# The first projection of an eight-core encoder: own tile in plain fp32, its splits moved behind it

**Profiler page.** The page is one execution under the profiler, slowest core; times in us unless marked ns, Lnnn a source line. Parts: engine busy times, 40 slices in busy tenths (PEclk is TensorE's granted clock), DMA queues, the critical chain, the costliest instruction groups (busy, mean ns, idle before and its releaser), DMA issues.

```text
span 489.0 us, 6693 instructions; the slowest of 8 cores (487.9 to 489.0 us)
## 1 busy us (share of the span) xinstructions
PE 460.5 (94%) x2218; PEld 363.8 (74%) x2218; DVE 366.9 (75%) x368; ACT 305.9 (63%) x379; POOL 18.2 (4%) x35
## 2 busy tenths in 40 slices
PE   1799999999999999999999999999996999999994
PEld 1588888888899899897788888854456566877772
DVE  2879665755487677967999988515987767999993
ACT  3654368533433546829977776427837586999962
POOL 0007100000000000000000000000210000000001
PEclk9999999999999999999999999999997799999998
DMA  8999079420099644599999999999999999999901
GB/s 231 329 335 322 3 218 320 151 87 0 9 306 334 233 153 170 184 300 342 348 342 347 344 345 308 338 347 340 294 312 314 316 319 338 338 287 352 332 9 21
DMA packets 17953, 126.18 MB, mean 258 GB/s; under 512 B 1984, under 2 KB 2112, under 8 KB 3072
## 3 DMA queue, kind: packets, MB, share of 16 engines
q1 hardware_dynamic: 17920, 125.76, 77.9%
HBM read 125.49 MB, written 0.26 MB: 257 GB/s over the span
## 4 chain that ended last, share of the span: by engine, by line
PE 72%; issue 11%; DVE 7%; ACT 6%; DMA 3%; SPq 0%; DVEq 0%; ACTq 0%
PE ps L1300 17%; PE ps L1302 16%; PE ps L1301 16%; PE ps L1614 4%; ACT wH L523 4%; DMA raw<-weights 3%; PE ps L1453 2%; PE ps L1306 2%; PE ps L1307 2%; PE ps L1699 2%; PE ps L1409 1%; PE ps L1320 1%; DVE lo_more L864 1%; DVE rows_dve L1148 1%; DVE wL L864 1%
## 5 line engine op out<-in xcount | busy, mean ns | idle before, releaser
L864 DVE TENSOR_TENSOR wL<-raw,wH 128x2048 fp32r<-128x2048 f32 x68 | 154.6, 2288 | 15.4 <-ACT wH L523 10.5
L523 ACT ACTIVATE wH<-raw 128x2048 fp32r<-128x2048 f32 x68 | 129.8, 1916 | 27.2 <-PE ps L1302 14.8
L864 DVE TENSOR_TENSOR lo_more<-raw_more,wH 128x2048 fp32r<-128x2048 f32 x32 | 73.0, 2285 | 6.9 <-ACT wH L523 6.9
L523 ACT ACTIVATE wH<-raw_more 128x2048 fp32r<-128x2048 f32 x32 | 61.1, 1914 | 2.4 <-PE ps L1302 2.4
L1300 PE MATMUL ps<-wH,hnH 128*128 128x512 f32 x96 | 38.3, 399 | 0.1
L1301 PE MATMUL ps<-wH,hnL 128*128 128x512 f32 x96 | 37.4, 390 | 0.0
L1300 PE MATMUL ps<-wH,hfH 128*128 128x512 f32 x88 | 35.4, 402 | 0.4 <-DVE lo_more L864 0.3
L1306 PE MATMUL ps<-wH,hf 128*128 128x512 f32 x84 | 34.4, 410 | 0.8 <-DVE hf L896 0.2
L1301 PE MATMUL ps<-wH,hfL 128*128 128x512 f32 x88 | 34.4, 391 | 0.0
L1614 PE MATMUL ps<-raw,hn 128*128 128x512 f32 x72 | 32.0, 594 | 0.0
L1302 PE MATMUL ps<-wL,hnH 128*128 128x512 f32 x80 | 31.2, 390 | 0.0
(11 more groups left out here) (288 smaller groups left out, 970.6 us busy)
## 6 DMA issues: line engine op xcount, KB each, us to landing
raw<-weights SPq DMA_DIRECT2D x79, 1024.0 KB, 13.2
raw_more<-weights SPq DMA_DIRECT2D x35, 1024.0 KB, 11.7
bias_rows<-rows SPq DMA_DIRECT2D x2, 1024.0 KB, 14.4
xrow<-xw SPq DMA_DIRECT2D x3, 512.0 KB, 13.6
mrow<-mem SPq DMA_DIRECT2D x1, 1024.0 KB, 21.7
x<-xw SPq DMA_DIRECT2D x1, 512.0 KB, 3.4
fin_row<-rows SPq DMA_DIRECT2D x1, 512.0 KB, 13.5
out<-res SPq DMA_DIRECT2D x1, 256.0 KB, 2.9
```

The source lines that it names most:

```text
L523: A(wH[:, i % HI, :], raw_slots[SLOT[n]], ACT.Copy).then_inc(hi_ready, 1)
L864: V.tensor_tensor(lo_slots[SLOT[n]], raw_slots[SLOT[n]], wH[:, i % HI, :].bitcast(F32), ALU.subtract).then_inc(lo_ready, 1)
```

**Timings so far.**

| what | before |
|---|---|
| median of 3 runs | 491.36 us (490.82 to 510.89) |
| profiled execution, its time | 490.51 us |
| its span, slowest core | 489.0 us (cores 487.9 to 489.0) |
| TensorE matmul busy | 460.5 us (94%) |
| VectorE, ScalarE busy | 366.9 us (75%), 305.9 us (63%) |
| share of PE in the chain that ended last | 72% |

**Reference program.**

```python
def rmsnorm(x, g):
    xf = x.astype(F32)
    y = xf * lax.rsqrt(jnp.mean(xf * xf, axis=-1, keepdims=True) + EPS)
    return (y * g.astype(F32)).astype(x.dtype)
...
    mem_n = rmsnorm(mem, mem_norm_g)
    for layer in range(DEPTH):
        hn = rmsnorm(x, norm_mix_g[layer])
        if mixer == 0:
            proj = hn @ a_w_in[j] + a_b_in[j]
            m_out = hgrn2_mixer(proj[..., :-X_WIDTH], lb_all[layer], a_onorm_g[j])
...
    q, fz, i, g = jnp.split(h, 4, axis=-1)
    v = i.astype(F32)
```

**Change tried.** The own tile's first column half is no longer three fp32r products per row block but one fp32 product, from the raw chunk and from the unsplit normed rows (kept in a new buffer, `hn0`). `lo` of chunks 0 and 1, which overwrites the raw chunk, waits for these products (`own_done`, `v_acc`). For tiles 1 to 3 the products with `hnH` come first, over both chunks and with both parts of the weights, then the next tile's transposes, then the products with `hnL`. Twelve products of the identity with itself run on TensorE before the first tile is there. The orders on ScalarE and VectorE change with this: `norm_hi(0)` stands ahead of `hi(0)`, `root(1)` ahead of `hi(1)`, `lo(0)` behind `scale(1)`, `norm_gain(1)` ahead of `lo(1)`, `lo(2)` behind `norm_lo(3)`. The table of bounds moves behind the second half's values, and the bias rows are fetched ahead of the memory rows.

```diff
+WARM_UP = 12
...
+        hn0 = place("hn0", [P, KT, P], at=at_f)
...
+        own_done = sem("own_done")
...
-            to = hn1[:, 4 * (g % 2):4 * (g % 2) + 4, :] if g // 2 == MIX1 else xg[:, g % 2, :].rearrange("p (k t) -> p k t", t=P)
+            to = (hn0, hn1)[g // 2 == MIX1][:, 4 * (g % 2):4 * (g % 2) + 4, :] if g // 2 in (MAIN, MIX1) else xg[:, g % 2, :].rearrange("p (k t) -> p k t", t=P)
...
             square(0)
             root(0)
+            norm_hi(0)
             hi(0)
-            norm_hi(0)
             square(1)
+            root(1)
             hi(1)
-            root(1)
+            norm_hi(1)
             square(2)
             root(2)
-            norm_hi(1)
...
             def lo(n):
                 i = PLACE[n]
                 dve.wait_ge(hi_ready, i + 1)
+                if n == FIRST["i"]:
+                    dve.wait_ge(own_done, 1)
+                if n == FIRST["i"] + 1:
+                    dve.wait_ge(v_acc, 1)
...
             norm_gain(0)
-            norm_lo(0, (0,))
-            lo(0)
-            norm_lo(0, (1,))
+            norm_lo(0)
             mean(1)
             scale(1)
+            lo(0)
+            norm_gain(1)
             lo(1)
             mean(2)
-            norm_gain(1)
             scale(2)
             norm_lo(1)
             mean(3)
-            scale(3)
             norm_gain(2)
             norm_lo(2)
-            lo(2)
+            scale(3)
             norm_gain(3)
             norm_lo(3)
+            lo(2)
             ahead(FIRST["i"])
...
-            bounds()
             for t in range(TILES):
                 value(1, t)
...
+            bounds()
...
-            def first_rows(c):
+            def own_rows(c, first, last):
 
                 n = FIRST["i"] + c
...
+                pe.wait_ge(n_gain, c + 1)
+                pe.wait_ge(landed[SLOT[n]], 16)
+                for kk in range(first, last):
+                    k = 4 * c + kk
+                    ins = mm(ps[:, 0, :], hn0[:, k, :], raw_slots[SLOT[n]][:, kk * BLK:(kk + 1) * BLK], start=(k == 0), stop=(k == KT - 1))
+                if last == 4:
+                    ins.then_inc(v_acc if c else own_done, 1)
+
+            def prior_rows(t):
+
+                wide = lambda k: part(FIRST["i"] + k // 4, k % 4)
+                for k in range(KT):
+                    if k % 4 == 0:
+                        pe.wait_ge(n_hi, 2 * t + k // 4 + 1)
+                        pe.wait_ge(hi_ready, PLACE[FIRST["i"] + k // 4] + 1)
+                    mm(ps[:, t, :], hnH[:, t, k, :], wide(k)[0], start=(k == 0), stop=False)
+                for k in range(KT):
+                    if k % 4 == 0:
+                        pe.wait_ge(lo_ready, PLACE[FIRST["i"] + k // 4] + 1)
+                    mm(ps[:, t, :], hnH[:, t, k, :], wide(k)[1], start=False, stop=False)
+                if t < TILES - 1:
+                    turn(t + 1)
+                for k in range(KT):
+                    if k % 4 == 0:
+                        pe.wait_ge(n_lo, 2 * t + k // 4 + 1)
+                    ins = mm(ps[:, t, :], hnL[:, t, k, :], wide(k)[0], start=False, stop=(k == KT - 1))
...
             pe.wait_ge(consts, 1)
+            for i in range(WARM_UP):
+                mm(ps[:, 0, 0:P], ident[:, :], ident[:, :], start=True, stop=True)
             turn(0)
-            first_rows(0)
+            own_rows(0, 0, 4)
+            own_rows(1, 0, 2)
             turn(1)
-            first_rows(1)
-            turn(2)
+            own_rows(1, 2, 4)
             for t in range(1, TILES):
-                pe.wait_ge(n_lo, 2 * t + 2)
-                for c in range(2):
-                    value_rows(0, t, c)
-                if t < 2:
-                    turn(t + 2)
+                prior_rows(t)
```

More of the change, by code:

```diff
@@ L439, in _ @@
                 if n == 4:
+                    sp.dma_start(bias_rows[:, :], rows_in[0:1, 0:2 * D].partition_broadcast(P)[:, 0, :]).then_inc(in_rows, 16)
                     sp.dma_start(mrow[:, :, :], mem.rearrange("t p d -> p t d")).then_inc(in_mem, 16)
-                    sp.dma_start(bias_rows[:, :], rows_in[0:1, 0:2 * D].partition_broadcast(P)[:, 0, :]).then_inc(in_rows, 16)
                 if n == FIRST["gu0"] + 4:
@@ L606, in _ @@
             ahead(FIRST["i"] + 2)
+            norm_hi(4)
+            norm_hi(5)
             act.wait_ge(lb_shift, 1)
             A(sm(LB, 0, NLB * NH), sm(LB, 0, NLB * NH), ACT.Exp).then_inc(lb_exp, 1)
-            norm_hi(4)
-            norm_hi(5)
             ahead(FIRST["i"] + 3)
@@ L882, in norm_gain @@
                     dve.wait_ge(n_tr, g + 1)
-                    if g >= 2 and u != MIX1:
+                    if g >= 4 and u != MIX1:
                         dve.wait_ge(n_hi, split_before(u, half) - 1)
@@ new lines, in prior_rows @@
+            def prior_rows(t):
[15 more added lines that the diff above has]
+                    ins = mm(ps[:, t, :], hnL[:, t, k, :], wide(k)[0], start=False, stop=(k == KT - 1))
+                    if t == TILES - 1 and k % 4 == 3:
+                        ins.then_inc(chunk_done, 1)
+                if t < TILES - 1:
```

**Estimate beforehand.** The prediction took TensorE, running without a gap from about 24.6 us, as the bound: 3.7 us gained in the first stage, about 1 us lost waiting for the first value, about 3 us left; 488.3 us, range 486.5 to 490.5.

**Effect.** New time over old: 1.0056, so slower.

The changed kernel takes 494.12 us (median of 5 runs, lowest 493.45) against 491.00 us before: the ratio is 1.0056, with a 95% interval of 1.0036 to 1.0076, so it is slower by about 2.7 us. The time of its profiled execution is 494.12 us, its span 492.6 us (cores 489.0 to 492.6) against 489.0 us. Some executions of most kernels were disturbed (507 us and more); the ratios and the medians from here on leave those out, and by such medians the changed kernel takes 493.77 us and the one before 490.95 us.

A forecast was written before the change was run, and what follows sets the result against it.

The forecast's parts named there:

- within 2%: Whole kernel: time within 2% of before, chance 0.96; faster by over 2% 0.02, slower by over 2% 0.02.
- later stages are bound by TensorE ... so they shift along: After the first stage: bound by TensorE and by chunks its progress frees, later stages keep the gain of about 3 us.
- 16 x 0.23 = 3.7 us gained: First stage: at 24.5 us TensorE would have 56 of the three tiles' 72 products left, gaining 3.7 us.
- the wait for the first value: Second half's start: first value near 39.3 us, its bank wanted near 38.3, so TensorE waits about 1 us.
- The size of the fp32 product: Own tile: 24 products become 8 of fp32, at no more than 0.48 us each.
- tile 1's 16 upper products: First stage: 16 products run while VectorE splits chunk 1 and scales tile 2, leaving 56 of 72 at 24.5 us.
- chunk 1 landed no earlier: First stage: chunk 1, landing at 15.79 us before, lands no earlier after the change.
- The way named as the strongest to no gain: VectorE holds each prior tile another microsecond and the value wait doubles, ending at 491.5 us; no chance given.

**Why the prediction was wrong.**

The prediction, 488.3 us with 486.5 to 490.5 as its range, had TensorE 3.7 us ahead in its list of matmuls after the first stage (the first column half of the values), 1 us of that given back at once, and the rest carried to the end. The measured time was 494.12 us. Two things make up the miss of 5.8 us: a loss of about 2.7 us for which the sum had no term, and a gain of about 3 us that didn't reach the slowest core. The 0.96 on "within 2%" came true all the same, but without merit: a gain of 0.6% was forecast and a loss of 0.6% measured.

- **The main cause, and the step that failed first: "later stages are bound by TensorE ... so they shift along".** The diff also moved the small table of bounds on VectorE (3.9 us with the wait for its exponential) to a place between the last value and the split of the third query chunk, which TensorE needs at once. The prediction's sum had no term for that. TensorE waited there for 2.13 us (from the matmul that began at 70.79 us to 73.31 us on core 6), and on four of eight cores the granted clock fell to 1.2 GHz behind the wait: six matmuls at 0.43 us in place of 0.23, and slower transposes, about 1.5 us more. The kernel before with this move alone took 494.23 and 494.42 us, slower by a ratio of 1.0070 (1.0045 to 1.0094); the changed kernel with only the bounds moved on, to a place where VectorE was idle, took 491.14 us, 1.0000 (0.9988 to 1.0011) of the kernel before. So the place of the bounds accounts for the whole loss.
- **The old place isn't free either.** With the bounds put back where they were and all else changed, the kernel took 493.56 us: TensorE then waited 2.0 us at the transposes of the second memory tile (rows that the cross-attention reads). VectorE had lost the time that made that place harmless: on core 0 it wrote the first value at 39.61 us, where before it was 38.00, since it idled 2.72 us for the fourth tile's transposes with the third chunk's split queued behind them. With that split put ahead again the first value came at 37.84 us and the kernel took 492.26 us.
- **The gain: "16 x 0.23 = 3.7 us gained" went in three parts of about 1.2 us on core 6.** First, the 16 products with tile 1's upper part were done at 25.7 us there, not at 24.5. Second, the lower ones began only at 26.93 us, behind a wait of 0.43 us and the transposes of tile 2. The sum left these transposes out: in the kernel before, they began at 23.47 us and so were nearly over at 24.5. Third, the second column half began at 41.86 us, where the 56 products left (12.9 us) and tile 3's transposes (0.8 us) would have ended near 40.6; 0.64 us of that was the wait for the first value. The order on VectorE is behind a part of this: with the third chunk's split put ahead (and the bounds in their old place) the first memory tile's transposes began 1.80 us earlier than before the change as the mean of eight cores, against 0.63 to 1.19 us in the five kernels with this first stage and without that order, from one execution each. Whether those 1.80 us would reach the end with the bounds out of the way wasn't run.
- **The size of the fp32 product was wrong too.** The prediction took the fp32 product at no more than 0.48 us, from 72 records in 38.2 us in the convolution; the row alone gives 0.53. A product is two such records: the own tile's eight products were 16 records, 0.43 us apart at full clock (four products in 3.67 us on core 0), 0.86 us for one product. At full clock the own tile thus takes 8 x 0.86 = 6.9 us of TensorE time where its 24 fp32r products take 24 x 0.23 = 5.5 us; it can gain only by not waiting for splits. On core 0, whose clock stayed, tile 1's 16 upper products were still done at 24.6 us, as forecast, so there the price alone cost nothing. The page "FP8 and Floating Point Precision" of the Trainium skill, section "TensorE Precision Notes", gives true fp32 four passes through the array. The trace agrees roughly: 0.86 us is 3.7 times one fp32r product of 0.23 us.
- **And many own products ran at half the clock.** On core 6 the six products ahead of tile 1's transposes took 8.09 us, with the granted clock at 0.50 (1.2 GHz) from 11 to 16 us and at 1.00 from 17 us, after TensorE had been idle for 2.40 us. (In the kernel before, the own tile's first four fp32r products took 2.04 us on that core too, and four of them 1.07 us later on.) The Trainium skill's page "TensorE: Matmul & The Clock Gate", section "Part 1: The HAM clock gate", says that the throttled state is the default and that activity releases it. The trace agrees in that the clock rose again while matmuls ran, both here and behind the wait at 73 us (0.50 from 75 to 78 us, 0.91 in the next). What this half clock cost at the end isn't shown. With 11 more identity products in the idle gap, and the bounds in their old place, all own products ran at full pace, yet the first memory tile came no earlier (46.37 us as the mean of the cores, 46.26 without them) and the time stayed at 493.54 us; there, a wait for chunk 1 or the extra products took the place of the slow ones.
- **What this stage is worth to the end.** Where the first memory tile is turned, the changed kernel stood 0.65 us ahead as the mean of eight cores (46.80 against 47.45 us), but its last core, at 48.00 us, was behind the last one of before, at 47.89. With the bounds out of the way the same holds at the end, over seven executions against sixteen of the kernel before: the mean span of the cores was 488.0 against 488.6 us, the slowest core's 489.5 against 489.4. In the profiled one the slowest core, 1.1 us behind that of before (490.1 against 489.0), was the one whose own products began last, at 12.01 us, and ran at half the clock up to about 18 us. The metric is the slowest core, so nothing of the gain is left in it. That a late start or the half clock in this stage is what holds back the slowest core isn't proven.
- **What was right:** chunk 1 landed no earlier (16.53 us on core 6, 15.79 before), and the wait for the first value was there, 0.64 us where 1 us was forecast. The way named as the strongest to no gain, VectorE holding each prior tile a microsecond longer, had the right engine, but the wrong place: it ended at 491.5 us, where the wait behind the bounds made it 494.12.

**What to carry to other kernels.**

Go through every line of a diff that changes the order on a loaded engine, also the small ones, and look for what stands behind it: 3.9 us of tiny operations cost nothing in VectorE's idle stretch and 2.7 us of the end in front of a split. Where a sum says how far an engine stands ahead in its list, count all of the list, also the transposes that a new order has put off. Before a record's duration is used as the price of an operation, count its records against the program's calls. And where the metric is the slowest core, a gain as the mean over cores isn't a gain yet: here 0.6 us as the mean was nothing at the slowest.

**What the runs showed of the hardware that wasn't expected.**

- A wait of 1.9 to 2.1 us on TensorE, in the midst of work without gaps, was followed by a stretch at 1.2 GHz on some cores and not on others of the same execution. Behind the wait near 72 us it came on four of eight cores in the changed kernel (0.91 as the mean of 60 to 80 us) and on four in the kernel before with the bounds moved alone. Behind the wait near 54 us (0.91 or 0.92 in 40 to 60 us) it came on four of eight with the bounds put back, on five with the idle gap filled as well, on three without identity products, and on two with the third chunk's split put ahead. In the changed kernel it cost about 1.5 us beside the wait's 2.13 us: 12 matmuls on, core 0, whose clock stayed, was 2.85 us past the end of its wait, core 3 4.41 us.
- The granted clock of the profile isn't to be trusted at a program's start. Without identity products it reads 1.00 on all cores up to 20 us, while eight transposes took 1.94 us that later take 1.06, and twelve fp32 records on core 6 took 8.44 us where at full clock they are 0.43 us apart. With the identity products the same slow stretch reads 0.50.
- 12 identity products right at the start made the first transposes quick (1.06 us in place of 1.94) on seven of eight cores of the changed kernel and on four to eight in the others with them. But by the own tile's products the clock had gone again on six of eight in the changed kernel, and taking them out changed the time from 493.56 to 493.73 us, which is no difference.
